# Working and fetching the next round's rows ahead of each step in an expert-retrieval kernel

## What was changed

VectorE and ScalarE get a lead of one round: they work the rows of round n + 1 before their part of step n. TensorE keeps its order. GpSimd's order of requests, which was u(n), v(n) for the first three phases and u(n + 1), v(n) in the last, becomes u(n + 1), v(n) throughout. The wait for indices is set to the end of the part of the routing that makes them, and in ScalarE's first round of a phase the copy of `acc` moves behind the round's pairs. The two conditions of the last phase's first round (n == LAST) stay in `u_rows` and `v_rows` as they are.

```diff
+LEAD = 1
...
-        def run(rows_of, mixer, route, plans=PLANS):
+        def run(rows_of, mixer, route, plans=PLANS, lead=0):
...
+            def rows_at(n):
+                if n < PHASES * ROUNDS:
+                    rows_of(n // ROUNDS, n % ROUNDS, n % ROUNDS + 1)
+
+            for n in range(lead):
+                rows_at(n)
             for phase in range(PHASES):
                 following = side(phase + 1) if phase + 1 < PHASES else iter(())
-                plan = plans[phase]
-                for done, kinds in enumerate(plan):
-                    rows_of(phase, done, done + 1)
+                for done, kinds in enumerate((plans[phase] + [""] * ROUNDS)[0:ROUNDS]):
+                    rows_at(phase * ROUNDS + done + lead)
                     for kind in kinds:
...
-                if len(plan) < ROUNDS:
-                    rows_of(phase, len(plan), ROUNDS - GROUPS)
-                    rows_of(phase, ROUNDS - GROUPS, ROUNDS)
...
             def u_rows(n, pairs=range(HELD)):
                 ring, arrived, _ = u_place(n)
                 if n % GROUPS == 0 and pairs[0] == 0:
-                    pool.wait_ge(idx_ready, PACK * PACK * (n // GROUPS + 1))
+                    routed = next(first + heads for first, heads in PARTS if n // GROUPS % HEADS < first + heads)
+                    pool.wait_ge(idx_ready, PACK * PACK * (n // ROUNDS * HEADS + routed))
...
             u_rows(0)
-            v_rows(0)
-            for n in range(1, LAST):
+            for n in range(1, PHASES * ROUNDS):
                 u_rows(n)
-                v_rows(n)
-            u_rows(LAST)
-            for n in range(LAST, PHASES * ROUNDS):
-                if n + 1 < PHASES * ROUNDS:
-                    u_rows(n + 1)
-                v_rows(n)
+                v_rows(n - 1)
+            v_rows(PHASES * ROUNDS - 1)
...
-            run(gather, mixer, route, DVE_PLANS)
+            run(gather, mixer, route, DVE_PLANS, LEAD)
...
                         act.wait_ge(u_used, HELD + SLOTS // PACK * phase)
                         tokens(phase, first + n)
+                    for q in range(HELD):
+                        pair_of(first + n, q)
                     if phase and lo + n == 0:
                         earlier = PHASE_OF[phase - 1][1]
                         act.wait_ge(acc_done, phase)
                         tick(A.activation(h[:, earlier, 0:512], acc[:, 0:512], ACT.Copy))
                         link(A.activation(h[:, earlier, 512:D], acc[:, 512:D], ACT.Copy))
                         act.sem_inc(acc_read, 1)
-                    for q in range(HELD):
-                        pair_of(first + n, q)
...
-            run(gather, mixer, route)
+            run(gather, mixer, route, lead=LEAD)
```

## The program it belongs to

```python
def chunk(args):
    xc, ec, gc = args                      # tokens, their experts, their gates
    uc = jnp.take(u, ec, axis=0)           # a row of 1024 per token and expert
    z = jnp.einsum('td,ted->te', xc, uc)
    act = jax.nn.gelu(z) * gc
    vc = jnp.take(v, ec, axis=0)
    return jnp.einsum('te,ted->td', act, vc)
...
for layer in range(DEPTH):
    h = h + mixer(h)                       # recurrence, or attention over a shared K/V
    h = h + peer(h, ...)
```

## Baseline

| what | before |
|---|---|
| time, median of 3 | 1618.24 us |
| the profiled execution's own time, and its span | 1616.86 us, 1615.1 us |
| busy share PE, DVE, ACT, POOL | 68%, 66%, 47%, 64% |
| bytes moved, mean rate | 641.50 MB, 397 GB/s |
| rate by slices of 40 us: the first four, most others, the last | 346, 317, 327, 315; 408 to 414; 280 |
| the indirect DMAs' share of the time of 16 DMA engines | 83.6% |
| chain that ended last | DMA 33%, PE 24%, POOL 22%, issue 9%, DVE 7%, ACT 4% |

### One profiled run, no edit

One profiled execution on the slowest core, in us unless ns is written; L12 is line 12 of the kernel. 1 busy time (PEld: TensorE's weight loads), 2 busy tenths in 40 slices (PEclk: granted clock), 3 DMA queues, 4 the chain that ended last, 5 costly groups with the idle time before them and its releaser, 6 DMA issues.

```text
span 1615.1 us, 18050 instructions
## 1 busy us (share of the span) xinstructions
PE 1096.4 (68%) x5265; PEld 611.2 (38%) x5265; DVE 1060.4 (66%) x2633; ACT 753.7 (47%) x2538; POOL 1029.0 (64%) x1030
## 2 busy tenths in 40 slices
PE   7986777786876577765667668786667746444445
PEld 7974454353453144422233335343225313111111
DVE  2658978665675895865575688675557596767442
ACT  2224446454436453365543643535543747444442
POOL 0006766766666775667765777567776777777772
PEclk9999898887898799977787789888889878667778
DMA  9878999999999999999999999999999999999997
GB/s 346 317 327 315 409 411 412 410 412 409 412 411 410 409 407 411 414 409 409 409 413 412 408 391 410 412 412 409 409 411 391 392 409 409 409 410 409 410 409 280
DMA packets 163299, 641.50 MB, mean 397 GB/s; under 512 B 18522, under 2 KB 18818, under 8 KB 151170
## 3 DMA queue, kind: packets, MB, share of 16 engines
q0 software_dynamic: 147456, 536.94, 83.6%
q1 hardware_dynamic: 15746, 103.43, 15.8%
HBM read 639.24 MB, written 1.05 MB: 396 GB/s over the span
## 4 chain that ended last, share of the span: by engine, by line
DMA 33%; PE 24%; POOL 22%; issue 9%; DVE 7%; ACT 4%; POOLq 0%; ACTq 0%; DVEq 0%; PEldq 0%
DMA v_ring<-in_v,idx_all 28%; PE acc L1617 11%; POOL u_ring L473 9%; POOL v_ring L473 9%; PE bank L1355 4%; DMA u_ring<-in_u,idx_all 4%; PE bank L1359 3%; DVE u_ring L967 2%; PE bank L1333 2%; POOL w_ring L473 2%; POOL arena L473 2%; PE bank L1567 2%; DMA arena<-in_v,idx_all 1%; ACT ez L1235 1%; ACT diag L1243 1%
## 5 line engine op out<-in xcount | busy, mean ns | idle before, releaser
L1617 PE MATMUL acc<-v_ring,diag 128*64 128x512 f32 x1536 | 462.1, 751 | 293.7 <-DMA v_ring<-in_v,idx_all 202.5
L473 POOL DMA_INDIRECT u_ring<-in_u,idx_all x448 | 457.5, 1021 | 278.6 <-issue 134.5
L473 POOL DMA_INDIRECT v_ring<-in_v,idx_all x448 | 449.4, 1003 | 239.0 <-PE acc L1617 121.3
L967 DVE SCALAR_TENSOR_TENSOR u_ring<-u_ring,xrep 128x1024 f32<-128x1024 f32 x336 | 397.7, 1225 | 274.1 <-DMA u_ring<-in_u,idx_all 269.2
L1617 PEld LDWEIGHTS acc<-v_ring,diag 128*64 128x64 f32 x1536 | 134.0, 169 | 598.2 <-issue 329.0
L1026 ACT ACTIVATE arena<-bank 128x512 f32<-128x512 f32 (+1 forms) x58 | 31.0, 552 | 366.5 <-PE bank L1355 185.9
L1238 ACT ACTIVATE act_w<-ez,gz 128x1 f32<-128x1 f32 x512 | 170.3, 380 | 8.5
L1235 ACT ACTIVATE ez<-zz,z 128x1 f32<-128x1 f32 x512 | 170.3, 379 | 8.6
L1230 ACT ACTIVATE zz<-z 128x2 f32<-128x2 f32 x256 | 49.9, 195 | 177.0 <-DVE u_ring L967 121.4
L1617 PE MATMUL acc<-arena,xrep 128*64 128x512 f32 x256 | 74.7, 739 | 82.2 <-DMA arena<-in_v,idx_all 78.2
L1617 PE MATMUL acc<-v_ring,xrep 128*64 128x512 f32 x256 | 72.6, 715 | 79.8 <-DMA v_ring<-in_v,idx_all 79.5
(11 more groups left out here) (179 smaller groups left out, 1395.2 us busy)
## 6 DMA issues: line engine op xcount, KB each, us to landing
w_ring<-in_wall SPq DMA_DIRECT2D x80, 1024.0 KB, 8.4
u_ring<-in_u,idx_all POOLq DMA_INDIRECT x448, 14.3
v_ring<-in_v,idx_all POOLq DMA_INDIRECT x448, 14.2
kept<-in_wall SPq DMA_DIRECT2D x6, 1024.0 KB, 12.7
u_ring<-in_wall SPq DMA_DIRECT2D x4, 1024.0 KB, 10.0
arena<-in_wall SPq DMA_DIRECT2D x3, 1024.0 KB, 10.7
h<-in_x SPq DMA_DIRECT2D x2, 512.0 KB, 8.6
xrep<-in_gains SPq DMA_DIRECT2D x2, 512.0 KB, 14.2
```

Source lines behind the costliest of these rows:

```text
L473: nc.gpsimd.indirect_dma_start(out=ring[:, r, :], out_offset=None, in_=table, in_offset=bass.IndirectOffsetOnAxis(ap=idx_all[:, at:at + 1] ...
L967: ins = V.scalar_tensor_tensor(out=ring[:, r, :], in0=ring[:, r, :], scalar=1.0, in1=token_rows(first + n)[r % PACK], op0=ALU.mult, op1=AL ...
L1617: ins = M(acc[half(r % PACK), s], diagonal((first + n) * RING + r), ring[:, r, s], start=False, stop=last and q + PACK == RING)
```

## Measured

New time over old: 1.0154, so slower.

The changed kernel takes 1642.51 us (median of 4 runs, 1641.75 to 1644.98) against 1617.74 us for the kernel before on the same chip: 1.0154 times as long, 95% interval 1.0137 to 1.0172, or 24.8 us more. The predicted time was 1627 us, in a range of 1611 to 1637 us.

The account below looks back on a forecast made before the run. The prediction took the kernel as bound by its transfers from the first gather to the end. 1618 - 4 (earlier diagonals) + 9 (last phase) + 3 (first round) + 1 (token rows) = 1627 us, range 1611 to 1637 us.

Parts of the forecast that it names:

- Last phase: At the last phase's start, u of round 48 waits for the last ring chunk and transfers run dry: 9 us lost.
- The rival: Enough rows in flight at the last phase's start cover the wait, all sags vanish: 1613 us; chance of faster 0.22.
- First round: At the start, u of round 1 stands before v of round 0 and waits for VectorE's first pair: 3 us lost.
- Token rows: At a phase's start, ScalarE's token rows stand behind a step needing TensorE's last matmuls: 1 us lost in all.
- Gain of 4 us from earlier diagonals: Near 1250 us TensorE waits for diag; the lead makes diagonals earlier, gaining 4 us of the sags' 5.5.
- three short sags of the mean transfer rate: Stretches at 393, 378 and 393 GB/s against 411, costing 1.8, 2.4 and 1.3 us, together 5.5 us.

## Looking back

### Why the prediction was wrong

The direction was right, and so was its main reason, that GpSimd issues in order and now meets some waits too early. One price was off by ten times, and one gain did not exist. Against the predicted sum of -4 + 9 + 3 + 1 = 9 us stand about 0 + 11.8 + 1.3 + 9.9 = 23.0 us as the runs have it; the other 1.8 us no run takes apart.

- **Main cause of the 24.8 us (1642.5 against 1617.7 us).** GpSimd stands at the head of its queue for something that is not ready, and the transfers run dry. Putting v of round 47 back before u of round 48 alone gave back 11.8 us; writing the token rows of phases 1 and 2 ahead of ScalarE's step 14 alone gave back 9.9 us. Those two, with v of round 0 before u of round 1, took the kernel to 1619.5 us, 23.0 us under the change, with the lead and the new order kept elsewhere.
- **Last phase: mechanism right, size a little short.** The prediction said that u of round 48, which lands in w_ring, would wait behind the matmuls of round 46 and the last ring chunk, with v of round 46 the last thing asked for, and put 9 us on the dry time. That is what the trace shows: GpSimd stands 23.25 us, the chunk runs from 1283.00 to 1286.84 us behind round 46's last pair, and the rate is 175 GB/s from 1280 to 1300 us. Putting v of round 47 back in front gave 11.8 us, although half of the stand (11.42 us) came back at the v ring. The rival, that enough rows would be in flight to cover the wait, did not happen.
- **First round: the wait right, its cost not shown.** Three microseconds were expected for u of round 1 in front of v of round 0; GpSimd waited 3.26 us there. It was not run by itself. The run with all three places changed leaves 23.0 - 11.8 - 9.9 = 1.3 us for it, which is less than the intervals of these runs can tell from nothing.
- **Token rows: the step that failed.** The prediction named the place (ScalarE's token rows behind a step that needs TensorE's last matmuls) and put 1 us on it in all, without adding up the chain. It measured 9.9 us over two phases. Before, the token rows came behind step 15, which is empty. Now they come behind step 14. At the start of phase 1 the chain is TensorE's matmuls of round 14, two chunks of 3.84 and 3.74 us, ScalarE's 7.66 us of standing for them, the scores, and 4.66 us of token rows. VectorE stood 15.45 us for that and GpSimd 12.35 us (12.53 us at the start of phase 2), with at most 16 transfers asked for, u of the new phase's first round and v of the round before. The same summing as was done for the last phase would have shown it.
- **Gain of 4 us from earlier diagonals: the second failed step.** The prediction took three short sags of the mean transfer rate for 5.5 us of lost time and credited 4 us of it to earlier diagonals. The diagonals did come earlier: in the first three phases the waits of TensorE's weight loads for them fell from 268.8 to 28.4 us, while its waits for rows of the v ring rose from 282.0 to 411.1 us over the kernel. But it paid nothing. With the three places changed, and u of round 49 asked for before v of round 47 so that the last long wait went too, the rate from 1200 to 1300 us was 410 GB/s instead of 396, and the kernel took 1618.56 us against 1617.89 us (0.9998 to 1.0017 times). The step that failed is that a sag of the mean rate is time lost.

### What to carry to other kernels

When one engine asks for all transfers in order, moving a request forward moves everything behind it to that request's wait; so add up, at each boundary between stages, the whole chain that releases the request, and set it against the transfers then in flight. A lead of the engines and the order of their transfers belong together: here the lead alone took 1664.7 us, the order alone 1786.37, both 1642.51, and both with three places mended 1619.5. A short sag of the mean transfer rate is not yet time to be had: look whether all DMA engines finish together, at the end of the trace or in how far apart a transfer's completions come.

### What the runs showed that I had not expected

As long as the transfers of this kernel are kept supplied, the 16 DMA engines drift apart, and a dry stretch brings them together again. The traces hold the time of each of the 16 completions of a transfer. A pair is two transfers and has 32. The table gives the time from the first to the last of a pair's 32, in us, as the median over the pairs that landed in the stretch (in the changed kernel over 456 of its 512 pairs, since one record of the others' counter is missing):

| landed, us | before | changed kernel | three places mended | and the last long wait removed |
|---|---|---|---|---|
| 150 to 250 | 3.7 | 3.3 | 4.3 | 3.3 |
| 1100 to 1200 | 10.1 | 4.4 | 9.6 | 10.7 |
| 1320 to 1400 | 8.0 | 3.2 | 3.7 | 12.9 |
| 1500 to 1600 | 9.9 | 4.8 | 4.7 | 14.8 |
| time of the kernel | 1617.15 to 1617.89 | 1642.51 | 1619.5 | 1618.56 |

With the three places mended the transfers still fell to 229 GB/s over 20 us at the last phase's start, by the mean rate 8.9 us of transfers. The spread there shrank from 10.5 to 3.7 us, and the kernel without that hole was no faster by more than the noise (1.0008 against 1.001 times the kernel before). In the changed kernel the engines were only 4.8 us apart at that place, the hole was 13.8 us deep, and it did cost.

The ends of the traces show the same. In the kernel before and in the one with the last long wait removed, the mean rate falls to 81 and 55 GB/s from 1600 to 1605 us, and to 17 and 35 GB/s from 1605 to 1610 us, while TensorE still waits for rows. Up to 1595 us some 16 packets are in flight at any time, from 1605 us on mostly one or two. The changed kernel, which ran dry several times, moved 410 GB/s up to 1630 us and ended 11 us after that, where the kernel before ended 15 us after its last stretch at 401 GB/s. So part of a wait that lets the engines catch up is given back at the end. Whether it is the same engine that is behind throughout, and why, the traces do not say.
